# Pooled stage of a hybrid attention block: GpSimd's moving sums directly behind the rotated keys, five copies on ScalarE, another order on VectorE

## What was changed

GpSimd goes from the rotated keys straight to the moving sums. Five high parts go from GpSimd to ScalarE: the third and fourth pooled weights (`wu_hi(2)`, `wu_hi(3)`), the latents (`CKV`), `WP` and `WUV`. The two buffers of the sums alternate so that a group's first addition needs no wait for `pooled`. On VectorE the split of the third pooled weight moves between the scaling of the queries and that of the latents, the mean of the first group moves up directly behind `tm_norm`, and the differences behind it stand in another order.

```diff
 # GpSimd, behind the rotated keys
-        wu_hi(2)
-        pool.wait_ge(S["tm_norm"], NT)
-        pool.tensor_scalar(CKV[:, HI], ...).then_inc(S["ckv_hi"], 1)
-        pool.wait_ge(S["wp_in"], 16)
-        pool.tensor_scalar(flat(WP[:, HI]), ...).then_inc(S["wp_hi"], 1)
-        pool.wait_ge(S["wuv_in"], 16)
-        pool.tensor_scalar(flat(WUV[:, HI]), ...).then_inc(S["wuv_hi"], 1)
         for i, g in enumerate(GORDER[:-1]):
             pool.wait_ge(S["u_out"], 2 * (i + 1))
-            src, dst = u, WIN[:, 0]
+            first = WIN_FIRST[i]                      # (0, 0, 1)
+            src, dst = u, WIN[:, first]
             for s in range(g + 1):
+                if i >= 1 and s == 1:
+                    pool.wait_ge(S["pooled"], i)
                 then(pool.tensor_tensor(dst[:, PADW:], src[:, PADW:], src[:, PADW - 2 ** s:PADW + SEQ - 2 ** s], ALU.add))
-                src, dst = dst, WIN[:, (s + 1) % 2]
-                if i == 0 and s == 1:
-                    wu_hi(3)
+                src, dst = dst, WIN[:, (first + s + 1) % 2]
...
-            pool.wait_ge(S["pooled"], i + 1)
+        pool.wait_ge(S["pooled"], GROUPS - 1)
 # ScalarE
         u_out(0)
+        act.wait_ge(S["wp_in"], 16)
+        act.activation(flat(WP[:, HI]), flat(WPraw[:]), ACT.Copy).then_inc(S["wp_hi"], 1)
+        act.wait_ge(S["wuv_in"], 16)
+        act.activation(flat(WUV[:, HI]), flat(WUVraw[:]), ACT.Copy).then_inc(S["wuv_hi"], 1)
+        act.wait_ge(S["wu_ready"], 2)
+        wu_hi(2)
         u_out(1)
+        act.wait_ge(S["tm_norm"], NT)
+        act.activation(CKV[:, HI], TMO[:, :, QR:QR + LAT], ACT.Copy).then_inc(S["ckv_hi"], 1)
         for t in range(4):
             lt_hi(t)
+        wu_hi(3)
 # VectorE
         for t in range(NT):
             ins = dve.scalar_tensor_tensor(TMO[:, t, 0:QR], TMO[:, t, 0:QR], RS[:, t:t + 1], GQ[:], ALU.mult, ALU.mult)
         then(ins)
+        wu_lo(2)
         inverse_root(SS[:, 8:16], 8, LAT, S["rs1"])
...
-        wu_lo(2)
-        dve.wait_ge(S["ckv_hi"], 1)
-        lo(CKV[:, LO], TMO[:, :, QR:QR + LAT], CKV[:, HI], S["ckv_ready"])
-        accumulate(6)
...
-        lt_lo(0)
-        lt_lo(1)
-        lt_lo(2)
-        lt_lo(3)
+        pooled(0)
+        accumulate(6)
         wu_lo(3)
+        for t in range(4):
+            lt_lo(t)
+        pooled(1)
+        dve.wait_ge(S["ckv_hi"], 1)
+        lo(CKV[:, LO], TMO[:, :, QR:QR + LAT], CKV[:, HI], S["ckv_ready"])
 # then WP and WUV low parts
-        pooled(0)
         for t in range(4, NT):
             lt_lo(t)
-            if t == 5:
-                pooled(1)
 # then the WUQ low part
+        pooled(2)
+        last_window()
+        pooled(3)
         pool_lo(0)
-        last_window()
-        pooled(2)
-        pooled(3)
         pool_lo(1)
```

More of the change, by code:

```diff
@@ L367, in hybrid_block, with win_last @@
     GORDER = list(range(GROUPS - 1, -1, -1))
+    WIN_FIRST = (0, 0, 1)
+    def win_last(i):
+        return (WIN_FIRST[i] + GORDER[i]) % 2
     WO1_ORDER = (0, 4, 1, 5, 2, 6, 3, 7)
@@ L782, in _ @@
         pool.memset(WIN[:, :, 0:PADW], 0.0).then_inc(S["kr_ready"], 1)
-        wu_hi(2)
-        pool.wait_ge(S["tm_norm"], NT)
-        pool.tensor_scalar(CKV[:, HI], TMO[:, :, QR:QR + LAT], 1.0, 0.0, ALU.mult, ALU.add).then_inc(S["ckv_hi"], 1)
-        pool.wait_ge(S["wp_in"], 16)
-        pool.tensor_scalar(flat(WP[:, HI]), flat(WPraw[:]), 1.0, 0.0, ALU.mult, ALU.add).then_inc(S["wp_hi"], 1)
-        pool.wait_ge(S["wuv_in"], 16)
-        pool.tensor_scalar(flat(WUV[:, HI]), flat(WUVraw[:]), 1.0, 0.0, ALU.mult, ALU.add).then_inc(S["wuv_hi"], 1)
         for i, g in enumerate(GORDER[:-1]):
@@ L1038, in _, with wu_hi, u_out @@
             tm_squares(t)
-        def u_out(i):
+        def wu_hi(g):
+            act.wait_ge(wu_in[g % 2], 16 * (g // 2 + 1))
+            act.activation(flat(WU[:, g % 2, HI]), flat(WUraw[:, g % 2, LO]), ACT.Copy).then_inc(S["wu_hi"], 1)
+        def u_out(i, hfs=(0, 1)):
             g = GORDER[i]
-            for hf in range(2):
+            for hf in hfs:
                 act.wait_ge(S["u_done"], 2 * i + hf + 1)
@@ L1582, in pooled @@
                 dve.wait_ge(S["windowed"], i + 1)
-                sums = WIN[:, (0, 1, 0, 1)[g], PADW:]
+                sums = WIN[:, win_last(i), PADW:]
             else:
```

## What the kernel has to compute

```python
proj = h @ w_in                                # 256 q, 128 latent, 64 rope key, 4 x 128 pooled columns
c_q, c_kv = rmsnorm(cq_raw, g_q), rmsnorm(ckv_raw, g_kv)
k_rope = apply_rope(kr_raw, cos, sin)
...
for g, w in enumerate((2, 4, 8, 16)):          # pool_mixer, u = the pooled columns
    csg = cs[:, :, g]                          # running sum of u over the tokens
    lagged = jnp.pad(csg, ((0, 0), (w, 0), (0, 0)))[:, :S]
    pooled.append((csg - lagged) / count)      # trailing mean over w tokens
pooled = jnp.stack(pooled, axis=2) - ug
y = einsum('bsgc,gcd->bsgd', pooled, w_pool) * pool_scale
```

## Baseline

| | before |
|---|---|
| time, median of 3 runs (lowest to highest) | 1015.59 us (1013.91 to 1015.86) |
| time of the profiled execution | 1014.19 us |
| its span in the trace | 1012.4 us |
| TensorE busy | 983.2 us (97%) |
| VectorE busy | 650.7 us (64%) |
| ScalarE busy | 450.7 us (45%) |
| GpSimd busy | 434.2 us (43%) |
| mean granted TensorE clock | 0.993 of full speed |

### Its profile

How to read it: one execution, slowest core, us unless ns; L and a number is a source line. 1 busy time by engine, 2 the same in 40 slices (tenths; PEclk the granted TensorE clock), 3 DMA queues, 4 the chain that set the end, 5 groups by cost and what they waited for, 6 DMA issues and landing times.

```text
span 1012.4 us, 12496 instructions
## 1 busy us (share of the span) xinstructions
PE 983.2 (97%) x4577; PEld 806.0 (80%) x4577; DVE 650.7 (64%) x783; ACT 450.7 (45%) x763; POOL 434.2 (43%) x351
## 2 busy tenths in 40 slices
PE   7999989999999999999999999999999999999997
PEld 2698867797778887888888888888888888888885
DVE  4738987677624459985764754754756865747763
ACT  1673356877512566533243243243243442634442
POOL 1534785699522240065445445445442300038503
PEclk9999999999999999999999999999999999999999
DMA  8913100645015252645545545545547998765632
GB/s 310 378 39 105 63 1 2 200 132 167 1 42 166 84 159 60 188 166 166 177 146 156 173 151 156 169 154 155 168 154 271 315 352 331 250 203 171 216 111 119
DMA packets 119976, 165.19 MB, mean 163 GB/s; under 512 B 8742, under 2 KB 61802, under 8 KB 119916
## 3 DMA queue, kind: packets, MB, share of 16 engines
q1 hardware_dynamic: 119916, 164.40, 48.6%
HBM read 124.26 MB, written 40.11 MB: 162 GB/s over the span
## 4 chain that ended last, share of the span: by engine, by line
PE 80%; POOL 9%; DVE 5%; issue 2%; DMA 2%; ACT 1%; SPq 1%; POOLq 0%
PE PS L2385 40%; PE PS L2419 21%; PE PS L2022 11%; POOL MODACC L837 4%; PE PS L2096 4%; POOL MODRING L836 2%; PE PS L2051 1%; POOL WO0lo L846 1%; DMA ADAS<-in_w_ada 1%; PE PS L2072 1%; DVE GT L1443 1%; DMA MODRING<-in_w_ada 1%; POOL WIN L799 1%; PE PS L2334 1%; DVE TMO L1559 0%
## 5 line engine op out<-in xcount | busy, mean ns | idle before, releaser
L2419 PE MATMUL PS<-RE 128*128 128x512 f32 x924 | 210.2, 389 | 0.0
L2419 PEld LDWEIGHTS PS<-RE 128*128 128x128 f32 x924 | 173.5, 188 | 36.4 <-issue 0.5
L1456 DVE TENSOR_TENSOR RE<-REraw,RE 128x1024 fp32r<-128x1024 f32 x77 | 109.2, 1457 | 71.4 <-ACT RE L1292 70.3
L1292 ACT ACTIVATE RE<-REraw 128x1024 fp32r<-128x1024 f32 x77 | 81.4, 1061 | 102.0 <-DMA REraw<-t_scratch 65.1
L2385 PE MATMUL PS<-HT,WS 128*128 128x512 f32 x528 | 123.4, 389 | 0.1
L2385 PE MATMUL PS<-HB,WS 128*128 128x512 f32 x528 | 123.3, 389 | 0.0
L2385 PEld LDWEIGHTS PS<-HT,WS 128*128 128x128 f32 x528 | 99.1, 188 | 21.0 <-issue 0.5
L2385 PEld LDWEIGHTS PS<-HB,WS 128*128 128x128 f32 x528 | 99.1, 188 | 20.5
L2385 PE MATMUL PS<-HT,W 128*128 128x512 f32 x480 | 110.8, 390 | 0.0
L2385 PEld LDWEIGHTS PS<-HT,W 128*128 128x128 f32 x480 | 90.0, 188 | 18.6
L1872 DVE TENSOR_TENSOR SG<-PS,PV 128x512 f32<-128x512 f32 x22 | 15.1, 685 | 96.2 <-PE PS L2385 85.7
(11 more groups left out here) (284 smaller groups left out, 1856.8 us busy)
## 6 DMA issues: line engine op xcount, KB each, us to landing
REraw<-h_scratch SPq DMA_DIRECT2D x77, 256.0 KB, 4.8
h_scratch<-SG SPq DMA_DIRECT2D x55, 256.0 KB, 2.4
TW<-in_w_down SPq DMA_DIRECT2D x22, 512.0 KB, 4.5
t_scratch<-TW SPq DMA_DIRECT2D x44, 256.0 KB, 5.0
REraw<-t_scratch SPq DMA_DIRECT2D x44, 256.0 KB, 5.2
ADA<-in_w_ada SPq DMA_DIRECT2D x9, 1024.0 KB, 9.1
REraw<-in_w_down SPq DMA_DIRECT2D x33, 256.0 KB, 6.3
X<-in_x SPq DMA_DIRECT2D x16, 512.0 KB, 9.3
```

The lines of the kernel that those rows point to most:

```text
L1292: act.activation(RE[e][:, HI], REraw[e][:, LO], ACT.Copy).then_inc(S["d_hi"], 1)
L1456: dve.tensor_tensor(out_, full, hi.bitcast(F32), ALU.subtract).then_inc(ready, 1)
L2419: ins = pe.matmul(PS[:, D_BASE[p] + j, :], RE[e][:, a, 0, tok(j)], RE[e][:, b, 1, :], start=p in (1, 2, 7) and i == 0 and x_ == 0, stop=i ...
```

## A guess before measuring

TensorE, busy 97% of the span, was taken to bound the kernel. Its new wait of about 9 us, against 4.2 us regained, meant 4.5 to 5 us lost: 1020.0 us predicted, range 1014.5 to 1023.5.

## On the chip

Run time stayed within half a per cent, up by 0.44%.

| | before | after |
|---|---|---|
| time, median of 8 runs each (lowest to highest) | 1014.54 us (1011.80 to 1015.86) | 1018.51 us (1017.15 to 1020.68) |
| ratio to before, 95% interval | | 1.0044 (1.0032 to 1.0057) |
| span of the profiled execution | 1012.4 us | 1017.0 us |
| TensorE busy | 983.2 us | 983.3 us |
| mean granted TensorE clock | 0.993 | 0.99 |

The account below looks back on a forecast made before the run.

Parts of the forecast that it names:

- VectorE is delayed by GpSimd's additions: Before the latents' scaling: the first group's four additions and two corrections cost VectorE some 8 us, the second group's first addition 1.9.
- the two small corrections: GpSimd's small operations in the first group's moving sum, counted with its four additions in some 8 us of VectorE delay.
- A GpSimd copy that leaves this stretch gives back 1.1 us: Before the latents' scaling: a GpSimd copy no longer runs there, which gives VectorE back 1.1 us.
- The split ahead of the scaling adds its own time: On VectorE, a split put ahead of the latents' scaling makes the latents about 1.2 us later.
- TensorE waits about 9 us: At the first latent transposes: latents come at about 116 us, and TensorE, issuing in order, waits about 9 us.
- Some 4.2 us of later waits come back: Pooled stage: of TensorE's 5.1 us of waits for two low parts and the raw rotated queries, about 4.2 go.
- The sum, 4.5 to 5 us lost: Whole kernel: TensorE's wait of about 9 us against 4.2 us regained leaves 4.5 to 5 us lost.
- The loss is passed on whole: Later stages, bound by TensorE and a GpSimd chain from the query latents, pass on all 4.5 to 5 us.
- The way to the other side: VectorE's short operations slip between GpSimd's additions; latents at about 107.5 us, kernel about 1012; faster by over 0.2%: chance 0.14.

## Review

### Why the prediction was right

The forecast was 1020.0 us, slower, with a range of 1014.5 to 1023.5. Measured: 1018.51 us, 1.0044 times the kernel before.

The main cause is the one forecast. GpSimd's moving sum of the first group, started directly behind the rotated keys, runs beside VectorE's scaling of the query columns and the chain of small operations that leads up to the scaling of the latent columns, and each of the sum's four additions (1.89 us) holds one VectorE operation for nearly its whole length; GpSimd is held up once (one addition took 2.45 us). TensorE, which takes its instructions in order, then stands 8.3 us in front of the latent transposes. With the sums held until the latents were scaled (and the means of the first two groups later), the wait was gone and the kernel took 1008.68 us (0.9961 of before); with the early sum put into the kernel before, and nothing else moved but the copies that then stand behind it, the wait was 6.4 us and the kernel took 1016.73 us (1.0037).

The Trainium skill's page "SBUF — State Buffer", section "Who interferes with whom", says that a VectorE instruction with two SBUF inputs contends with a GpSimd instruction that reads SBUF, and calls the port pair that the two share an exclusive lock. The trace agrees: an 8-column VectorE operation with two inputs in SBUF, which takes 0.17 us, ran 1.82 us and ended 0.03 us behind the addition that it met.

The steps, one by one:

- **VectorE is delayed by GpSimd's additions: right, somewhat oversized.** The forecast was 8 us for the first group's sum and 1.9 for the second group's first addition. Against the kernel with the sums held, two 8-column operations cost 1.65 and 1.58 us more (1.82 and 1.75 against 0.17) and the eight query scalings 3.66 (6.92 against 3.26; two of the eight took 2.01 and 2.61 us, the other six about 0.47): 6.9 us in place of 8. The split of the third pooled weight cost 1.57 more (2.80 against 1.23) in place of 1.9. That is 8.46 us in place of 9.9. So it was one held operation per addition, at 1.5 to 2.1 us each, and the two small corrections behind the additions, which the forecast counted too, held up nothing that can be seen. The split began only 0.21 us behind the addition that held it (108.28 and 108.07 us).
- **A GpSimd copy that leaves this stretch gives back 1.1 us: right, oversized.** The query scalings took 4.04 us in the kernel before, with that copy beside them, and 3.26 with GpSimd still: 0.8 us. With the split's own 1.2 us the terms as measured add up to 8.9 us, and the latents came 8.8 us later, counted from the start of the pooled groups.
- **The split ahead of the scaling adds its own time: right.** Forecast 1.2 us; with it put back alone the wait fell from 8.3 to 7.2 us and the kernel took 1015.38 us (1.0030). So the new order on VectorE is the smaller part.
- **TensorE waits about 9 us: right,** 8.3 measured, with the latents at 115.60 us where about 116 was forecast; 0.54 us of that time was a later start of the stage.
- **Some 4.2 us of later waits come back: right,** 4.4 by TensorE's waits for two low parts and for the raw rotated queries (5.1 us before, 0.7 after).
- **The clock was left out of the sum.** TensorE came out of the wait at half its clock (granted 0.50, 1.2 GHz), and the 16 transposes took 3.68 us in place of 1.91; 1.67 us more up to the next group and 0.24 in that group. With TensorE kept busy through the wait they took 1.97 us, and the kernel took 1015.05 us (1.0025).
- **The sum, 4.5 to 5 us lost, came out near in part by luck.** Up to the pooled products the stage took 5.46 us longer. Without the 1.9 us of the clock, for which the sum had no term, that is about 3.6 us; the hold-up, 1.4 us oversized, stood in for most of it.
- **The loss is passed on whole: right up to the output projection,** which starts 6.2 us later in the profiled execution. Its span is only 4.6 us longer because the profiled execution of before ran its first 24 matmuls there at a lower clock (7.29 against 5.69 us). That this comes of the change is not shown: of the four other kernels, two show such slow matmuls at the start of that projection and two don't, in one profile each.
- **The way to the other side,** that VectorE's short operations slip through between the additions and the kernel takes about 1012 us, did not come about: two of them got through per addition, but one of the two waited for nearly the whole of it.

### What to carry to other kernels

An engine that is off the critical path is not free to start early when its operations and those of an engine on the path hold each other up: look at what the other engine does in the stretch into which the work moves, and count each long operation there as a delay of the short ones. Here the rest of the change was good: with the sums held and the first two means back in about their old places, but the copies on ScalarE and the split ahead, the kernel was 0.39% faster than before. A wait that lets TensorE fall to its lower clock costs more than its length: here 1.9 us on top of 8.3.

### What the runs showed of the hardware that was not expected

For their length, short operations suffer most. A link of a chain of 8-column operations can cost nearly a whole addition: 1.82 us and 1.75 us for two operations of 0.17 us each. It need not have two inputs: with the split put back behind the scaling, an 8-column operation with a single input in SBUF took 1.74 us and ended 0.02 us behind the addition that it met.

What reads PSUM was not held. With the sums held, VectorE's latent difference, which has one input in PSUM (where TensorE writes its products) and one in SBUF, took 0.54 us at 116.28 us, in the middle of a GpSimd addition (116.15 us, 1.89 us long); the difference of WP, with both inputs in SBUF, took 2.38 us beside such an addition, where it took 0.69 us in the changed kernel with GpSimd still. So in this kernel the differences from PSUM are what can be put beside GpSimd's additions.

The lower clock at the start of the output projection follows a wait of 1.3 to 2.2 us in all six profiles, and three of them show it (granted 0.79 over 8 us in the kernel before; 24 matmuls in 7.2 to 7.3 us against 5.7) while three don't. What decides it was not tried.
